# Hybrid attention and state-space layer: another order of blocks in the second pass, and index tiles 6 and 7 moved with it

## The diff under test

`ORDERS[1]`, the order of the second pass, now begins with the block of index keys (block 0), and u blocks 21 to 25 stand one place later in it: at places 1, 4, 7, 10 and 13, where they stood at 0, 3, 6, 9 and 12. Index query blocks 1, 3, 5, 7 stand one place sooner, and so does the last one, block 8 (12 instead of 13). Tile 6 starts two halves sooner and has one half more; tile 7 starts one half sooner and has one half more. The load of tile 6's queries is issued two halves sooner. The scan's halves and every instruction stay as they are.

```diff
-... [BLOCKS[i] for i in (21, 0, 1, 22, 2, 3, 23, 4, 5, 24, 6, 7, 25, 8, 26, 27, 28)] + BLOCKS[9:21] + BLOCKS[29:])
+... [BLOCKS[i] for i in (0, 21, 1, 2, 22, 3, 4, 23, 5, 6, 24, 7, 8, 25, 26, 27, 28)] + BLOCKS[9:21] + BLOCKS[29:])
...
-TILE_AT = {2: (34, 7), 3: (41, 10), 4: (51, 12), 5: (63, 13), 6: (NA + 32, 28), 7: (NA + 60, 27)}
+TILE_AT = {2: (34, 7), 3: (41, 10), 4: (51, 12), 5: (63, 13), 6: (NA + 30, 29), 7: (NA + 59, 28)}
...
-                if n == NA + 36:
+                if n == NA + 34:
                     load_queries(6)
```

More of the change, by code:

```diff
@@ L102 @@
 NBLK = len(BLOCKS)
-ORDERS = ([BLOCKS[i] for i in (0, 1, 2, 3, 9, 4, 10, 5, 11, 6, 12, 7, 13, 8)] + BLOCKS[14:23] + BLOCKS[29:45] + BLOCKS[23:29], [BLOCKS[i] for i in (21, 0, 1, 22, 2, 3, 23, 4, 5, 24, 6, 7, 25, 8, 26, 27, 28)] + BLOCKS[9:21] + BLOCKS[29:])
+ORDERS = ([BLOCKS[i] for i in (0, 1, 2, 3, 9, 4, 10, 5, 11, 6, 12, 7, 13, 8)] + BLOCKS[14:23] + BLOCKS[29:45] + BLOCKS[23:29], [BLOCKS[i] for i in (0, 21, 1, 2, 22, 3, 4, 23, 5, 6, 24, 7, 8, 25, 26, 27, 28)] + BLOCKS[9:21] + BLOCKS[29:])
 def place_of(p, column):
```

## The computation

```python
h = _rmsnorm(x, g_pre) * (1.0 + scale) + shift
z = h @ w_in                       # 5,712 columns: q, k, v, iq, ik, iw, za, u, zs
...
s = jnp.einsum('bqhd,bsd->bqhs', iq, ik) * (IDX_DIM ** -0.5)
score = jnp.einsum('bqhs,bqh->bqs', jax.nn.relu(s), iw)      # index scores, 16 heads of 64
_, idx = lax.top_k(score, topk)                              # 256 keys of each prompt query
...                                                          # attention over the chosen keys
bu = jnp.einsum('gpc,btgc->btgp', b_bar, u_blk)              # state-space scan over u
_, hs = lax.associative_scan(combine, (a, bu), axis=1)
...
out = jnp.concatenate([attn, y_ssm], axis=-1) @ w_out
y = x + gate * _rmsnorm(out, g_post)
```

## Baseline

| what | before |
|---|---|
| time, median of 3 runs | 2128.26 us (2126.83 to 2128.89) |
| the profiled execution, its own time | 2128.59 us |
| its span in the trace | 2126.8 us |
| TensorE matmul busy | 2052.5 us, 97% of the span |
| VectorE busy | 1276.7 us, 60% |
| ScalarE busy | 741.9 us, 35% |
| GpSimd busy | 467.0 us, 22% |
| TensorE's share of the chain that ended last | 84% (VectorE 10%, DMA 2%) |
| products of the second pass (`h_hi_b`), first and last start | 901.3 to 1388.5 us |

### Profiler output for the unedited kernel

One profiled execution on the slowest core, in us unless ns is written; L12 is line 12 of the kernel. 1 busy time (PEld: TensorE's weight loads), 2 busy tenths in 40 slices (PEclk: granted clock), 3 DMA queues, 4 the chain that ended last, 5 costly groups with the idle time before them and its releaser, 6 DMA issues.

```text
span 2126.8 us, 32770 instructions
## 1 busy us (share of the span) xinstructions
PE 2052.5 (97%) x12820; PEld 1816.8 (85%) x12820; DVE 1276.7 (60%) x2298; ACT 741.9 (35%) x1325; POOL 467.0 (22%) x657
## 2 busy tenths in 40 slices
PE   4899999999999999999999899999899999999998
PEld 3478989999999999999989889999677777887886
DVE  4545442778697873355579989865567662223453
ACT  4331222232424224422243154553455533222240
POOL 0002443980110112023247455600000000000100
PEclk9999999999999999999999999999999999999999
DMA  9984666435453453387757447543322322225753
GB/s 363 361 222 101 187 173 167 107 104 153 124 139 91 114 202 101 84 247 206 240 156 219 145 119 218 170 141 124 90 54 67 99 54 90 79 79 178 260 161 119
DMA packets 432380, 324.72 MB, mean 153 GB/s; under 512 B 122937, under 2 KB 377441, under 8 KB 430681
## 3 DMA queue, kind: packets, MB, share of 16 engines
q1 hardware_dynamic: 417218, 297.85, 48.0%
q0 software_dynamic: 4176, 16.78, 2.2%
q10 hardware_dynamic: 10832, 8.00, 1.3%
HBM read 264.52 MB, written 62.23 MB: 154 GB/s over the span
## 4 chain that ended last, share of the span: by engine, by line
PE 84%; DVE 10%; DMA 2%; ACT 1%; issue 1%; SPq 0%; DVEq 0%; ACTq 0%
PE ps_z L1806 15%; PE ps_z L1808 14%; PE ps_z L1807 14%; PE ps_l L3228 3%; PE ps_l L3229 3%; PE ps_l L3230 3%; PE ps_l L2672 3%; PE ps_o L2707 3%; DVE top L1630 2%; PE ps_t L2683 1%; PE ps_o L3229 1%; PE ps_o L3230 1%; PE ps_o L3228 1%; PE ps_t L3228 1%; PE ps_t L3229 1%; PE ps_t L3230 1%
## 5 line engine op out<-in xcount | busy, mean ns | idle before, releaser
L1806 PE MATMUL ps_z<-h_hi_a,w_hi 128*128 128x384 f32 (+2 forms) x1264 | 438.2, 347 | 0.0
L1808 PE MATMUL ps_z<-h_hi_a,w_lo 128*128 128x384 f32 (+2 forms) x1264 | 429.2, 340 | 0.0
L1807 PE MATMUL ps_z<-h_lo_a,w_hi 128*128 128x384 f32 (+2 forms) x1264 | 428.6, 339 | 0.0
L1437 DVE TENSOR_TENSOR w_lo<-w_raw,w_hi 128x1024 fp32r<-128x1024 f32 (+1 forms) x132 | 182.7, 1390 | 300.1 <-ACT w_hi L1102 299.4
L1806 PE MATMUL ps_z<-h_hi_b,w_hi 128*128 128x384 f32 (+1 forms) x720 | 250.0, 347 | 7.3 <-DVE w_lo L1437 7.2
L1102 ACT ACTIVATE w_hi<-w_raw 128x1024 fp32r<-128x1024 f32 (+1 forms) x180 | 186.4, 1053 | 179.5 <-PE ps_z L1808 171.1
L1806 PEld LDWEIGHTS ps_z<-h_hi_a,w_hi 128*128 128x128 f32 (+1 forms) x1264 | 236.7, 187 | 13.7 <-issue 4.7
L1808 PE MATMUL ps_z<-h_hi_b,w_lo 128*128 128x384 f32 (+1 forms) x720 | 242.8, 337 | 0.0
L1807 PE MATMUL ps_z<-h_lo_b,w_hi 128*128 128x384 f32 (+1 forms) x720 | 242.5, 337 | 0.0
L1808 PEld LDWEIGHTS ps_z<-h_hi_a,w_lo 128*128 128x128 f32 (+1 forms) x1264 | 236.7, 187 | 4.5
L1807 PEld LDWEIGHTS ps_z<-h_lo_a,w_hi 128*128 128x128 f32 (+1 forms) x1264 | 237.0, 187 | 3.7
(11 more groups left out here) (578 smaller groups left out, 3968.6 us busy)
## 6 DMA issues: line engine op xcount, KB each, us to landing
w_raw<-in_w_in SPq DMA_DIRECT2D x168, 512.0 KB, 4.1
wada<-in_w_ada SPq DMA_DIRECT2D x32, 1024.0 KB, 14.2
o_raw<-in_w_out SPq DMA_DIRECT2D x84, 256.0 KB, 3.0
wg<-in_w_ada SPq DMA_DIRECT2D x32, 512.0 KB, 5.8
slabs<-in_w_out SPq DMA_DIRECT2D x44, 256.0 KB, 4.1
zt<-z_sb SPq DMA_DIRECT2D x28, 384.0 KB, 3.1
slabs<-in_x_prompt POOLq DMA_DIRECT2D x8, 1024.0 KB, 7.9
zt<-z_sb SPq DMA_DIRECT2D x36, 192.0 KB, 4.0
```

The lines of the kernel that those rows point to most:

```text
L1437: V.tensor_tensor(w_lo[r][:, :, 0:m], w_raw[r][:, :, 0:m], w_hi[s][:, :, 0:m].bitcast(F32), ALU.subtract).then_inc(w_lo_ok, 1)
L1806: M(out, hi, H_HI[p][:, kk, cols], start=kk == 0, stop=False)
L1807: M(out, hi, H_LO[p][:, kk, cols], start=False, stop=False)
L1808: return M(out, lo, H_HI[p][:, kk, cols], start=False, stop=kk == KB - 1)
```

## Measured

About level: a run takes 0.46% more time than it did.

The changed kernel takes 2135.6 us (median, 2132.92 to 2138.57) where the kernel before takes 2126.18 us beside it (2123.23 to 2128.89): a ratio of 1.0046, 95% interval 1.0035 to 1.0057, or 9.4 us slower by the medians. The profiled execution of the changed kernel took 2138.57 us, with a span of 2136.8 us.

What follows compares the result with a forecast made beforehand. TensorE was taken to bound the second pass, except where a full VectorE makes it wait for `w_lo`. Scan waits of +5 us and about +1 us on VectorE sum to 6 us, giving 2134 us, between 2121 and 2142.

Steps and rivals of the forecast that it cites:

- The scan's inputs would be some 2 us later: Second pass, scan: `uy` and `p_in` some 2 us later in batches 0 to 4, TensorE waiting about 1 us each: +5 us.
- The load would be held until the u block's stores have landed: SyncE's queue: eight stores taking 3.66 us stand just ahead of the load that reads them, which waits until they land.
- VectorE's full stretch: Second pass: 22 rounds instead of 20 before `w_lo` of NA + 55, 4.4 us more; VectorE starts about 3 us sooner: +1 us.
- The other side, 2116 us: Earlier start frees VectorE, removing 7.2 us of waits and 5.2 us of clock dips; faster by over 0.2%: chance 0.22.
- The base: Time of the kernel before from which the forecast counted: 2128 us, used in 2128 - 12 = 2116 us.

## Looking back

### Why the prediction was right in direction, and where its terms were off

The change made the kernel 9.4 us slower (ratio 1.0046, interval 1.0035 to 1.0057); the prediction was 2134 us, 6 us above its base, and 2135.6 us was measured. The main cause is what it put first: with the u blocks one place later in the order, their eight stores stand just ahead of the load of the scan's inputs on SyncE's queue, the inputs come late, and TensorE waits for them. In the changed kernel it waits 6.2 us ahead of the scan's input products, where before it waited for none; with the new order of blocks alone, and the tiles where they were, it waits 5.7 us and the kernel is slower by 0.42% (0.27% to 0.57%), most of the change's 0.46%; with u blocks 21 to 24 back in their places 0.3 us of these waits is left. A second, smaller part comes from the moved tiles.

Point by point:

- **The scan's inputs would be some 2 us later, and TensorE would wait about 1 us in each of five batches, 5 us in all.** The sum was near, 6.2 us, but not its shape: 0.45, 1.72, 3.27 and 0.78 us in batches 0 to 3, and none in batch 4. The lateness was as forecast: measured against TensorE's arrival, `p_in` (the second of the two loads) was issued 1.5 to 2.6 us later in batches 0 to 3. In batch 1 it was issued 8.73 us before TensorE got there in the kernel before, and 6.17 us before in the changed one, 2.6 us less. In batch 2 it was issued 1.6 us later by the same measure (7.1 against 8.7 us), and it took 10.3 us from issue to landing where it had taken 8.1 us: that wait alone is half of the sum, and more of it is the slower landing than the later issue. In the three kernels with the eight stores just ahead of it this load took 9.5 to 10.3 us, and 8.1 to 8.8 us in the five others; what slows it was not taken apart. The wait of batch 2 was also followed by a fall of TensorE's clock, from 2.4 to 1.2 GHz for part of the next 20 us (a mean of 0.91), 1.8 us that the prediction had not counted. Such a fall does not come every time: after a wait of 2.75 us at the same place, in a kernel whose load did not wait for the stores, the clock stayed at 1.00.
- **The load would be held until the u block's stores have landed.** This step gave weight to the wrong reason. With that wait taken away, and the eight stores kept, TensorE still waited 5.0 us and the kernel was no faster (ratio 1.0060, 1.0043 to 1.0076). With one store in place of eight, and the wait kept, 0.5 us was left, and the kernel took 4.7 us less than the one without the wait (2130.45 against 2135.13 us). So it is mainly the time of eight issues on SyncE's queue, 3.8 to 5.0 us where one took 0.3 to 1.7 us, that makes the load late. The prediction had the time of the eight issues, but only as half of its reason. Whether the one store also helps by its form (it leaves out the re-ordering by steps) was not tested apart. The Trainium skill's page "DMA: Bandwidth & Descriptors", section "Issuing engines are not separate DMA queues", says that the time to initiate a DMA on the sequencer is usually small against the DMA itself. For one of these stores of 24 KB the trace shows a fifth to a third: 0.5 to 0.6 us of issue against 1.9 to 2.9 us from issue to landing. Eight of them in a row hold the queue for 3.8 to 5.0 us, longer than any batch's median from issue to landing.
- **VectorE's full stretch would cost about 1 us, as two more rounds of choosing keys stand ahead of the `w_lo` of half NA + 55 (`NA` is the first half of the second pass) and VectorE begins sooner.** The direction was right, the term too small and the place wrong. The wait ahead of half NA + 55 did not grow: it is 0.98 or 0.99 us in all four profiles with moved tiles, as in three of the four without. What grew are the waits ahead of NA + 43, 0.98 us where there was none, and of NA + 49, 3.9 us where there were 3.3 us. With u blocks 21 to 24 back in their places and the tiles still moved, the kernel was slower by 0.22% (0.10% to 0.34%); with u block 25 and index block 8 swapped alone, the only other difference, by 0.03% (-0.06% to 0.13%). The moved tiles, with the earlier load of tile 6's queries, are the 0.19% between, 4 us (2.6 us by the medians). The traces of these two show 2.5 us of it in the second pass (484.1 against 481.6 us): 1.6 us more of `w_lo` waits (5.9 against 4.3 us) and 0.7 us more of waits for ScalarE's relu, which the prediction did not have. Whether there is another 1.5 us, or only the width of the two intervals, stays open.
- **The other side, 2116 us, by taking away 7.2 us of `w_lo` waits and 5.2 us of clock.** Moving the tiles took away neither: the waits were 5.8 to 5.9 us in all four profiles with moved tiles, and 1.6 to 5.2 us of clock were lost in them. The 7.2 us was itself no fixed price, for a second profile of the unchanged kernel had 4.3 us of waits, 3.4 us of clock and a second pass 4.1 us shorter. The price was read from one execution.
- **The base.** That the time came out within 1.6 us of 2134 us is partly luck, as two things that the sum did not hold met: the loss was 9.4 us and not 6, and the kernel before took 2126.18 us where the forecast had started from 2128.26 us.

The parts, measured apart, are 0.42% for the order and 0.22% for the tiles with the swap; together the change costs 0.46%. The sum of 0.64% is above that, but within the widths of the intervals. The lengths of the second pass say the same: the changed kernel's is 7.3 us longer than in the first profile of the kernel before and 11.4 us longer than in the second, and in both comparisons the 6.2 us of scan waits are the largest part.

### What to carry to other kernels

Before a store is moved nearer to the load that reads it, count the issues of the store on the queue that both share and set them against the time that the load has to spare when it lands: here 3.8 to 5.0 us of issues met 0.5 to 1.4 us of spare time. One DMA in place of eight took the waits from 6.2 to 0.5 us with the dependence kept, so the time of the issues, and not the dependence, was what to change. That kernel left out a re-ordering that the scan needs, so it prices the stores and does not replace them; leaving the u blocks where they were brings the waits down to 0.3 us. A wait that one profile shows on a full engine should be seen in a second profile before a change is priced by its removal.

### What the runs showed of the hardware that was not expected

- The same VectorE subtraction of 128 x 1024 took 1.21 us when it began ahead of a GpSimd subtraction and 3.39 us when it began 0.07 us behind one; in the slow case it ended at 1189.79 us, 1.1 us after GpSimd's at 1188.71. The Trainium skill's page "SBUF — State Buffer", section "SBUF: two separate sides", says that a VectorE operation with two SBUF inputs and a GpSimd operation that reads SBUF share a port pair as an exclusive lock, held by the one that starts first for its whole instruction. The trace of the slow case agrees: VectorE's ended 1.1 us after GpSimd's, about its undisturbed length; in the other the two did not overlap. Where it took 3.39 us the next `w_lo` wait of TensorE was 3.9 us, and 1.0 us in the seven other profiles, where it took 1.21 or 1.22 us. No run changes this one instruction alone.
- The second pass began anywhere from 898.4 to 904.1 us in these eight profiles, though the kernels differ only in work of that pass. The time of one execution holds this spread and the pass's length does not; but the pass itself differed by 4.1 us between the two profiles of the unchanged kernel.
